# Attention projection: VectorE sums a block's squares ahead of its older work and multiplies by the norm

## The chip, the cores and the metric

The kernel runs on one core of a Trainium2 chip. Times are device microseconds of one execution; the number that counts is the median over runs. The engines of a core are TensorE (matrix products, PE in the profile; PEld are its weight loads), VectorE (DVE), ScalarE (ACT), GpSimd (POOL) and SyncE (SP), which here only issues the loads of the weights. Each works through its own list of instructions in order and waits for the others by semaphores.

## The reference, cut to what matters

The kernel computes two transformer blocks on 256 positions of 1024 features. The second block begins with a windowed attention with sinks. The change touches its input projection: after the product with `w_in`, every head of 64 features of the queries and keys is divided by its root mean square, multiplied by a gain and rotated in its first 16 features.

```python
def rms_norm_2(x, gain):
    xf = x.astype(jnp.float32)
    y = xf * lax.rsqrt(jnp.mean(xf * xf, axis=-1, keepdims=True) + EPS)
    return (y * gain.astype(jnp.float32)).astype(x.dtype)

def swa_sink_attention(u, w_in, q_gain, k_gain, sinks, w_out, cos, sin):
    qkv = u @ w_in
    q = qkv[..., :ATTN_Q_DIM].reshape(B, S, ATTN_HEADS, hd)                       # 16 heads of 64
    k = qkv[..., ATTN_Q_DIM:ATTN_Q_DIM + ATTN_KV_DIM].reshape(B, S, hkv, hd)      # 4 heads of 64
    v = qkv[..., ATTN_Q_DIM + ATTN_KV_DIM:].reshape(B, S, hkv, hd)
    q = partial_rope_2(rms_norm_2(q, q_gain), cos, sin)
    k = partial_rope_2(rms_norm_2(k, k_gain), cos, sin)
    ...
```

## The kernel before

Every product with a weight matrix is made in three passes, of numbers split into a rounded part and a rest (`w_hi`, `w_lo`; `aT_hi`, `aT_lo`). The weights come as items of 128 x 2048 numbers into three slots: SyncE loads an item (`raw`), ScalarE rounds it to `w_hi` (line 982), VectorE subtracts to get `w_lo` (line 1482), and both engines call this `split(i)`. ScalarE may round item i only when TensorE has finished item i − 2, so the slots and the order of these calls tie the three engines together.

The attention's projection has 1536 columns, six items, here called blocks 0 to 5: four of queries, one of keys, one of values. For block p the engines do this, each in a hand-written loop `attention_projection` (`p` is its pass):

- TensorE multiplies block p (line 417, 48 products) and, from p = 2 on, transposes the two head pairs of block p − 2 (`turn_heads`, line 546) when they are rotated (`heads_ready`). Behind block 5 it transposes blocks 3 and 4, and then the attention's scores begin (line 580).
- ScalarE copies block p from its bank into `proj` (line 1081, both halves of the positions at once), squares it into a buffer of its own (line 1130; not block 5), rounds the weight item three ahead (`split`, line 982), and copies the transposed heads of block p − 2 (line 1088).
- VectorE, in pass p: if p > 0, waits for `head_normed`, multiplies block p − 1 by the gain (line 1687) and rotates it (`rope`: four small products, line 1615, a difference, line 1617, and a sum, line 1618, which reports `heads_ready`). Then, if p < 5, it waits for the squares of block p, sums them over each head (line 1692) and turns the sums into mean plus epsilon (line 1694, `head_sums`). Then it splits the weight item three ahead (line 1482).
- GpSimd, for p = 0 to 4, waits for `head_sums`, takes the power −0.5 of the 8 values in each of the 128 rows (line 1386) and multiplies block p by them (line 1388, `head_normed`).

On VectorE `link` makes the next instruction wait until this one has written. Nothing reorders the work: what stands ahead in an engine's list runs ahead.

## Time and profile before

| | us |
|---|---|
| median of 3 runs (1584.69 to 1585.42) | 1584.78 |
| span of the profiled execution | 1581.8 |
| TensorE busy | 1480.5 |
| VectorE busy | 961.3 |
| ScalarE busy | 697.3 |
| GpSimd busy | 173.4 |
| attention projection: first product to last transposes' start | 603.5 to 649.4 |
| attention behind it | 649.4 to 703.5 |

The profile is one execution; its times count from the start of the span. Its span is 3.0 us shorter than the median of the runs. In the rows below a timeline row gives start, duration, engine, line, operation, tiles and, in brackets, how long the engine was idle before it and what released it. A row can stand for several instructions of one line (x4).

### The profile page before, as it was taken

Reading aid. Unit: us, or ns where it says so; the run is one execution under the profiler, and the core shown is the slowest. Engines: PE = TensorE matmul, PEld = TensorE weight load, DVE = VectorE, ACT = ScalarE, POOL = GpSimd, SP = SyncE. Lnnn points to the kernel's source line nnn. Section 1 sums busy time; section 2 is a strip of 40 time slices with the busy share of each in tenths; the row PEclk is TensorE's granted clock in tenths of the full one; section 3 lists DMA queues with packets and bytes.
Section 4 is the critical chain, followed back from the end, with each engine's and each line's share of the span. In section 5 each row is a group of like instructions: output and inputs, shape, how many; then the busy total and the mean of one; then the engine's idle time right before and its main releaser. Section 6 shows DMA issues by size and latency. Waiting matters only on the chain.

```text
span 1581.8 us, 26209 instructions
## 1 busy us (share of the span) xinstructions
PE 1480.5 (94%) x10681; PEld 1381.7 (87%) x10688; DVE 961.3 (61%) x1402; ACT 697.3 (44%) x1008; POOL 173.4 (11%) x137
## 2 busy tenths in 40 slices
PE   6999979989899998799999989998999998899998
PEld 6999979857899988568999979998899898899998
DVE  5555556655655555545666667985566565576665
ACT  5434444454434445444444445762233234444443
POOL 0000010000000004200000000205255440000000
PEclk9999989979999998679999999999999999999999
DMA  6655535402355553203545543440010013355452
GB/s 262 217 186 189 183 126 214 160 1 79 130 190 182 183 190 109 97 1 125 196 169 183 205 160 131 140 162 23 28 54 21 34 54 107 134 174 199 174 182 96
DMA packets 30318, 215.30 MB, mean 136 GB/s; under 512 B 3488, under 2 KB 3616, under 8 KB 4768
## 3 DMA queue, kind: packets, MB, share of 16 engines
q1 hardware_dynamic: 29808, 212.59, 37.9%
q0 software_dynamic: 432, 1.57, 0.3%
q8 instruction: 60, 0.98, 0.2%
q14 instruction: 18, 0.15, 0.0%
HBM read 213.10 MB, written 1.05 MB: 135 GB/s over the span
## 4 chain that ended last, share of the span: by engine, by line
PE 86%; DVE 7%; POOL 3%; ACT 2%; issue 1%; DMA 0%; SPq 0%; DVEq 0%; POOLq 0%; ACTq 0%
PE bank L417 68%; PE bank L888 3%; PE bank L875 3%; PE bank L580 2%; PE bank L884 2%; PE bank L592 1%; PE bank L621 1%; POOL stat L1386 1%; DVE arena L1941 1%; POOL stat L1357 1%; DVE w_lo L1482 1%; DVE aT_lo L1503 1%; PE bank L433 1%; PE bank L844 1%; DVE arena L1826 1%
## 5 line engine op out<-in xcount | busy, mean ns | idle before, releaser
L1482 DVE TENSOR_TENSOR w_lo<-raw,w_hi 128x2048 fp32r<-128x2048 f32 x192 | 439.8, 2291 | 232.2 <-ACT w_hi L982 232.2
L417 PE MATMUL bank<-aT_hi,w_hi 128*128 128x256 f32 x1728 | 494.8, 286 | 3.8 <-DVE aT_lo L1503 3.8
L417 PE MATMUL bank<-aT_lo,w_hi 128*128 128x256 f32 x1728 | 492.7, 285 | 0.0
L417 PE MATMUL bank<-aT_hi,w_lo 128*128 128x256 f32 x1728 | 492.6, 285 | 0.0
L982 ACT ACTIVATE w_hi<-raw 128x2048 fp32r<-128x2048 f32 x192 | 366.8, 1911 | 137.0 <-PE bank L417 133.6
L417 PEld LDWEIGHTS bank<-aT_hi,w_hi 128*128 128x128 f32 x1728 | 335.7, 194 | 7.0 <-issue 4.3
L417 PEld LDWEIGHTS bank<-aT_lo,w_hi 128*128 128x128 f32 x1728 | 335.7, 194 | 1.5
L417 PEld LDWEIGHTS bank<-aT_hi,w_lo 128*128 128x128 f32 x1728 | 335.3, 194 | 0.0
L417 PE MATMUL bank<-w_hi,aT_hi 128*128 128x256 f32 x592 | 174.7, 295 | 3.8 <-DVE hT_lo L1503 2.3
L417 PE MATMUL bank<-w_hi,hT_hi 128*128 128x512 f32 (+2 forms) x464 | 171.1, 369 | 1.9 <-DVE hT_lo L1597 1.9
L417 PE MATMUL bank<-w_hi,hT_lo 128*128 128x512 f32 (+2 forms) x464 | 170.7, 368 | 0.0
L417 PE MATMUL bank<-w_hi,aT_lo 128*128 128x256 f32 x592 | 170.4, 288 | 0.0
L417 PE MATMUL bank<-w_lo,aT_hi 128*128 128x256 f32 x592 | 170.3, 288 | 0.0
L417 PE MATMUL bank<-w_lo,hT_hi 128*128 128x512 f32 (+2 forms) x464 | 170.2, 367 | 0.0
L417 PEld LDWEIGHTS bank<-w_hi,aT_hi 128*128 128x128 f32 x592 | 116.7, 197 | 6.0 <-issue 5.6
L1357 POOL TENSOR_TENSOR stat<-stat 128x1 f32<-128x1 f32 (+1 forms) x22 | 15.8, 720 | 936.2 <-DVE stat L1537 417.2
L417 PEld LDWEIGHTS bank<-w_hi,aT_lo 128*128 128x128 f32 x592 | 116.7, 197 | 0.1
L417 PEld LDWEIGHTS bank<-w_lo,aT_hi 128*128 128x128 f32 x592 | 116.5, 197 | 0.0
L417 PEld LDWEIGHTS bank<-w_hi,hT_hi 128*128 128x128 f32 (+1 forms) x464 | 84.9, 183 | 15.8 <-DVE w_lo L1482 2.3
L417 PEld LDWEIGHTS bank<-w_lo,hT_hi 128*128 128x128 f32 (+1 forms) x464 | 84.8, 183 | 15.0
L417 PEld LDWEIGHTS bank<-w_hi,hT_lo 128*128 128x128 f32 (+1 forms) x464 | 85.0, 183 | 13.1
L1042 ACT ACTIVATE arena<-bank,par 128x256 f32<-128x256 f32 x48 | 27.1, 565 | 127.0 <-PE bank L417 127.0
(280 smaller groups left out, 1764.9 us busy)
## 6 DMA issues: line engine op xcount, KB each, us to landing
raw<-weights SPq DMA_DIRECT2D x199, 1024.0 KB, 4.9
post_gain<-post_gains POOLq DMA_DIRECT2D x3, 512.0 KB, 4.3
residual<-x SPq DMA_DIRECT2D x2, 512.0 KB, 4.0
out<-residual SPq DMA_DIRECT2D x2, 512.0 KB, 2.6
con<-consts SPq DMA_DIRECT2D x1, 872.0 KB, 11.5
par<-params SPq DMA_DIRECT2D x1, 837.0 KB, 7.5
con<-consts SPq DMA_DIRECT2D x1, 64.0 KB, 6.4
pos_i<-positions SPq DMA_DIRECT2D x1, 1.0 KB, 7.5
```

The costliest lines, as they stand in the source:

```text
L417: last = nc.tensor.matmul(to, lhsT, rhs, start=start and n == 0, stop=stop and n == 2)
L433: return nc.tensor.transpose(to, source[:, t, 128 * k:128 * k + 128], ident)
L580: last = nc.tensor.matmul(to[:, width * c:width * c + width], heads[rows, q, 128 * t:128 * t + 128], heads[rows, k, 0:width], start=False, ...
L592: last = nc.tensor.transpose(bank[6][:, 128 * b:128 * b + 128], expo[:, n % 3, 128 * b:128 * b + 128], ident)
L621: last = nc.tensor.matmul(to, proj[:, kt, v:v + 64], both[:, :, kt, :], start=starts and kt == 0, stop=ends and kt == t)
L875: last = nc.tensor.matmul(bank[4 * t][:, col[c]], level[t][n % 2][:, col[c]], inv[t][:, col[c]], start=True, stop=True)
L884: last = nc.tensor.matmul(bank[4 * t + 2][:, col[c]], inv_T[t][:, col[c]], prod[t][:, col[c]], start=True, stop=True)
L888: last = nc.tensor.matmul(bank[4 * t + 1][:, col[c]], prod[t][:, col[c]], inv_T[t][:, col[c]], start=True, stop=True)
L982: nc.scalar.activation(w_hi[:, i % 3, :], raw[:, i % 3, :], ACT.Copy).then_inc(w_hi_done, 1)
L1042: nc.scalar.activation(f_gate[:, f % 2, :], gate, ACT.Identity, scale=at_tile(tap, f, q, 2), bias=at_tile(bias, f, q))\
L1357: nc.gpsimd.tensor_tensor(result, value, half[:, 0:1].broadcast_to(result.shape), ALU.pow)\
L1482: nc.vector.tensor_tensor(w_lo[:, i % 3, :], raw[:, i % 3, :], w_hi[:, i % 3, :].bitcast(f32), ALU.subtract).then_inc(w_lo_done, 1)
```

## The change

VectorE's loop is put into another order. In pass p it first sums the squares of block p, then splits the weight item three ahead, and then does the work on block p − 1: gain, wait for `head_normed`, multiplication by the norm, rotation. The multiplication by the norm is new on VectorE; GpSimd loses it and its own link, and reports `head_normed` after the power.

```diff
@@ gpsimd, norm_heads
                     r = head_rstd[:, 8 * p:8 * p + 8]
-                    link(nc.gpsimd.tensor_tensor(r, r, half[:, 0:1].broadcast_to(r.shape), ALU.pow))
-                    v = proj[:, :, 256 * p:256 * p + 256].rearrange("p t (h d) -> p t h d", d=64)
-                    nc.gpsimd.tensor_tensor(v, v, spread(r.rearrange("p (t h) -> p t h", t=2), 64, 3), ALU.mult)\
+                    nc.gpsimd.tensor_tensor(r, r, half[:, 0:1].broadcast_to(r.shape), ALU.pow)\
                         .then_inc(head_normed, 1)
@@ vector, attention_projection
                 for p in range(6):
-                    if p:
-
-                        dve.wait_ge(head_normed, p)
-                        v = proj[:, :, 256 * p - 256:256 * p].rearrange("p t (h d) -> p t h d", d=64)
-                        gain = P("qk_gain")[:, 64 * (p == 5):64 * (p == 5) + 64]
-                        link(nc.vector.tensor_tensor(v, v, spread(spread(gain, 4, 1), 2, 1), ALU.mult))
-                        rope(p - 1, cos_sin[:, 0:2, :], cos_sin[:, 2:4, :])
                     if p < 5:
                         ...
                         nc.vector.tensor_scalar(r, r, 1.0 / 64, EPS, ALU.mult, ALU.add).then_inc(head_sums, 1)
                     split(FIRST["att_in"] + p + 3)
+                    if p:
+
+                        r = head_rstd[:, 8 * p - 8:8 * p].rearrange("p (t h) -> p t h", t=2)
+                        v = proj[:, :, 256 * p - 256:256 * p].rearrange("p t (h d) -> p t h d", d=64)
+                        gain = P("qk_gain")[:, 64 * (p == 5):64 * (p == 5) + 64]
+                        link(nc.vector.tensor_tensor(v, v, spread(spread(gain, 4, 1), 2, 1), ALU.mult))
+                        dve.wait_ge(head_normed, p)
+                        link(nc.vector.tensor_tensor(v, v, spread(r, 64, 3), ALU.mult))
+                        rope(p - 1, cos_sin[:, 0:2, :], cos_sin[:, 2:4, :])
```

VectorE's list before, from the split of pass 0 to the split of pass 1; the name behind "waits" is the semaphore, L1482 the split, L1687 the gain, L1615 to L1618 the rotation, L1692 and L1694 the sum and the mean:

```order
L1482 TENSOR_TENSOR w_lo<-raw,w_hi 128x2048 [waits w_hi_done]
L1687 TENSOR_TENSOR arena<-arena,par 128x2x256 [waits head_normed]
L1615 TENSOR_TENSOR arena<-arena,stat 128x64 [waits dve_step]
L1615 TENSOR_TENSOR arena<-arena,stat 128x64 x3
L1617 TENSOR_TENSOR arena<-arena 128x2x4x8 [waits dve_step]
L1618 TENSOR_TENSOR arena<-arena 128x2x4x8
L1692 TENSOR_REDUCE stat<-arena 128x8 [waits head_squares]
L1694 TENSOR_SCALAR stat<-stat 128x8 [waits dve_step]
L1482 TENSOR_TENSOR w_lo<-raw,w_hi 128x2048 [waits w_hi_done]
```

The same stretch of the changed kernel, to the end of the rotation of block 0; lines have moved by two or more (L1480 is the split, L1683 and L1685 sum and mean, L1692 the gain, L1694 the norm, L1613 to L1616 the rotation):

```order
L1480 TENSOR_TENSOR w_lo<-raw,w_hi 128x2048 [waits w_hi_done]
L1683 TENSOR_REDUCE stat<-arena 128x8 [waits head_squares]
L1685 TENSOR_SCALAR stat<-stat 128x8 [waits dve_step]
L1480 TENSOR_TENSOR w_lo<-raw,w_hi 128x2048 [waits w_hi_done]
L1692 TENSOR_TENSOR arena<-arena,par 128x2x256
L1694 TENSOR_TENSOR arena<-arena,stat 128x2x256 [waits head_normed,dve_step]
L1613 TENSOR_TENSOR arena<-arena,stat 128x64 [waits dve_step]
L1613 TENSOR_TENSOR arena<-arena,stat 128x64 x3
L1615 TENSOR_TENSOR arena<-arena 128x2x4x8 [waits dve_step]
L1616 TENSOR_TENSOR arena<-arena 128x2x4x8
```

The rotation of block 0 has moved behind the sum of block 1 and behind the split of pass 1, with that split's wait for ScalarE.

At the end of the loop VectorE's list before runs from the last sum and mean over the last rotation to the split and the attention's first maximum (L1704):

```order
L1694 TENSOR_SCALAR stat<-stat 128x8 [waits dve_step]
L1482 TENSOR_TENSOR w_lo<-raw,w_hi 128x2048 [waits w_hi_done]
L1687 TENSOR_TENSOR arena<-arena,par 128x2x256 [waits head_normed]
L1615 TENSOR_TENSOR arena<-arena,stat 128x64 [waits dve_step]
L1615 TENSOR_TENSOR arena<-arena,stat 128x64 x3
L1617 TENSOR_TENSOR arena<-arena 128x2x4x8 [waits dve_step]
L1618 TENSOR_TENSOR arena<-arena 128x2x4x8
L1482 TENSOR_TENSOR w_lo<-raw,w_hi 128x2048 [waits w_hi_done]
L1704 TENSOR_REDUCE stat<-bank 128x4 [waits scores_ready]
```

The end of the loop in the changed kernel, from the last split on:

```order
L1480 TENSOR_TENSOR w_lo<-raw,w_hi 128x2048 [waits w_hi_done]
L1692 TENSOR_TENSOR arena<-arena,par 128x2x256
L1694 TENSOR_TENSOR arena<-arena,stat 128x2x256 [waits head_normed,dve_step]
L1613 TENSOR_TENSOR arena<-arena,stat 128x64 [waits dve_step]
L1613 TENSOR_TENSOR arena<-arena,stat 128x64 x3
L1615 TENSOR_TENSOR arena<-arena 128x2x4x8 [waits dve_step]
L1616 TENSOR_TENSOR arena<-arena 128x2x4x8
L1704 TENSOR_REDUCE stat<-bank 128x4 [waits scores_ready]
```

The last split has moved from behind the last rotation to ahead of it. The lists of TensorE and ScalarE are the same in both kernels.

## Rows read from the trace of the kernel before

**Rows 1.** The chain that ended last: its shares by engine, whole span.
```profile
PE 86%; DVE 7%; POOL 3%; ACT 2%; issue 1%; DMA 0%; SPq 0%; DVEq 0%; POOLq 0%; ACTq 0%
```

**Rows 2.** Waits, 600 to 690 us: who waited for whom, total us, times, longest.
```profile
DVE arena L1687 <- POOL arena L1388: 11.5, 5, 2.7
...
PE bank L546 <- DVE arena L1618: 7.1, 2, 6.7
```

**Rows 3.** Timeline of GpSimd, 613 to 626 us: start, duration, instruction, idle before.
```profile
613.83 1.65 POOL L1386 TENSOR_TENSOR stat<-stat 128x8 f32<-128x8 f32 x1 [14.06 <-DVE stat L1694]
...
620.52 3.70 POOL L1386 TENSOR_TENSOR stat<-stat 128x8 f32<-128x8 f32 x1 [2.67 <-DVE stat L1694]
624.30 1.04 POOL L1388 TENSOR_TENSOR arena<-arena,stat 128x512 f32<-128x512 f32 x1
```

**Rows 4.** Timeline of VectorE, 614 to 623 us, and a softmax normalisation at 660.
```profile
614.66 2.29 DVE L1482 TENSOR_TENSOR w_lo<-raw,w_hi 128x2048 fp32r<-128x2048 f32 x1 [0.91 <-ACT w_hi L982]
617.89 0.69 DVE L1687 TENSOR_TENSOR arena<-arena,par 128x512 f32<-128x512 f32 x1 [0.94 <-POOL arena L1388]
618.62 0.63 DVE L1615 TENSOR_TENSOR arena<-arena,stat 128x64 f32<-128x64 f32 x4
...
619.42 0.22 DVE L1618 TENSOR_TENSOR arena<-arena 128x64 f32<-128x64 f32 x1
619.56 0.68 DVE L1692 TENSOR_REDUCE stat<-arena 128x8 f32<-128x512 f32 x1
...
620.43 2.29 DVE L1482 TENSOR_TENSOR w_lo<-raw,w_hi 128x2048 fp32r<-128x2048 f32 x1
...
660.33 0.69 DVE L1732 TENSOR_TENSOR arena<-arena,stat 128x512 f32<-128x512 f32 x1
```

**Rows 5.** Timeline of ScalarE: copies (L1081) and roundings (L982) of the projection.
```profile
617.33 0.60 ACT L1081 ACTIVATE arena<-bank 128x512 f32<-128x512 f32 x1 [2.70 <-PE bank L417]
...
618.50 1.90 ACT L982 ACTIVATE w_hi<-raw 128x2048 fp32r<-128x2048 f32 x1
623.08 0.60 ACT L1081 ACTIVATE arena<-bank 128x512 f32<-128x512 f32 x1 [2.69 <-PE bank L417]
...
629.27 0.60 ACT L1081 ACTIVATE arena<-bank 128x512 f32<-128x512 f32 x1 [2.64 <-PE bank L417]
...
641.64 0.60 ACT L1081 ACTIVATE arena<-bank 128x512 f32<-128x512 f32 x1 [2.63 <-PE bank L417]
642.13 1.90 ACT L982 ACTIVATE w_hi<-raw 128x2048 fp32r<-128x2048 f32 x1
```

**Rows 6.** Timeline of TensorE: first and last transposes of the projection's heads.
```profile
622.89 0.60 PE L546 MATMUL bank<-con,arena 128*128 128x128 f32 x4
...
649.37 1.11 PE L546 MATMUL bank<-con,arena 128*128 128x128 f32 x4 [6.74 <-DVE arena L1618]
```

**Rows 7.** TensorE idle elsewhere; then stretches: busy us (count) by engine, PEclk, DMA.
```profile
936.02 0.47 PE L417 MATMUL bank<-w_hi,hT_hi 128*128 128x512 f32 x1 [1.89 <-DVE hT_lo L1597]
...
979.54 0.62 PE L814 MATMUL bank<-stat,con 128*128 128x16 f32 x4 [2.05 <-DVE stat L1875]
...
1066.15 0.69 PE L776 MATMUL bank<-con,arena 128*128 128x128 f32 x2 [2.67 <-DVE arena L1835]
...
936.00:938.00 2.00, 1.98 (x9) 1.65 (x10) 1.89 (x1) 0.08 (x1) 0.00 (x0) 1.00 0.62 143
...
981.00:983.50 2.50, 2.50 (x14) 2.50 (x13) 2.46 (x5) 2.47 (x4) 0.00 (x0) 0.50 0.27 108
983.50:986.00 2.50, 2.50 (x22) 2.50 (x22) 2.47 (x4) 1.05 (x2) 0.00 (x0) 0.97 0.37 46
...
1069.00:1072.00 3.00, 3.00 (x16) 3.00 (x15) 0.06 (x1) 0.00 (x0) 0.00 (x0) 0.50 0.26 109
```

**Rows 8.** The same view of the attention: two stretches, columns as above.
```profile
649.30:690.00 40.70, 36.49 (x112) 22.34 (x116) 18.86 (x53) 16.62 (x69) 0.00 (x0) 0.50 0.08 27
690.00:703.00 13.00, 12.90 (x62) 7.20 (x60) 7.11 (x22) 6.79 (x22) 0.00 (x0) 1.00 0.00 0
```

## Prediction

> **What bounds the kernel now.** I read the chain that ended last first, because it says on which engine a microsecond counts. TensorE holds 86% of it, VectorE 7%, GpSimd 3% [rows 1]. The GpSimd and VectorE shares come from places where TensorE stands still. The second view, the waits from 600 to 690 us, shows such a place in the stage that the change touches: TensorE's transposes of the heads wait 6.7 us, once, for the last rotary addition on VectorE, and VectorE's gain multiplication waits 11.5 us in all for GpSimd's norm multiplication [rows 2]. So the stage has two speeds. TensorE projects a block of 256 columns in 5.75 us (the copies at 617.33 and 623.08), or in 6.19 us where it also transposes a pair of heads (623.08 to 629.27) [rows 5]. The chain squares, sum, power, norm, gain, rotation takes longer: GpSimd's power starts at 620.52, runs for 3.70 us, and its multiplication adds 1.04 us [rows 3]. VectorE falls back from block to block, but TensorE doesn't feel that until its sixth block is done: it transposes block p − 2 behind block p, and the first transposes, at 622.89, start without a wait [rows 6]. All the delay is collected at the end, where the transposes start at 649.37 after 6.74 us of idleness [rows 6].
>
> **The schedule that the change makes.** I call C(p) the start of ScalarE's copy of block p; before, C(1) is 617.33, C(2) 623.08, C(3) 629.27 and C(5) 641.64 [rows 5]. The transposes behind a block start 0.19 us before its copy (622.89 against 623.08) [rows 5, 6]. The new loop body is: sum of squares, split of a weight item, and only then gain, norm and rotation of the block before. The point that decides is the split. It waits for ScalarE's rounded half of the item, and ScalarE makes that half only after it has copied and squared the block which TensorE has just finished. Before, the rotation of block p − 1 stood ahead of this wait; now it stands behind it.
>
> From C(p) on, the rotation of block p − 1 is ready after these steps, if VectorE is free: the rounding starts 1.17 us after the copy (618.50 against 617.33) and takes 1.90 us [rows 5]; the split follows 0.03 us later (620.43) and takes 2.29 us; 0.03 us of handing over; the gain takes 0.73 us (617.89 to 618.62); the norm 0.73 us; the rotation 1.02 us (from 618.62 to the end of its last addition, 619.42 + 0.22) [rows 4]. The sum is 7.90 us. The norm multiplication on VectorE is the one operation that this stage did not have. The nearest row is the softmax normalisation, of the same tiles and size, 0.69 us [rows 4]; with the hand-over of the gain that is 0.73 us. The end below is the rotation's 0.63 us for four small multiplications, the end above GpSimd's 1.04 us [rows 3, 4]. I take the nearest row; the ends move each term below by −0.1 to +0.35 us.
>
> Block 2: TensorE wants to transpose block 0 at 622.89; the rotation is ready at 617.33 + 7.90 = 625.23. **A stall of 2.34 us** that was not there. Block 3: C(3) moves to 629.27 + 2.34 = 631.61, the transposes are wanted at 631.42. VectorE, free at 625.2, needs 0.87 us for sum and mean (619.56 to 620.43) [rows 4], gets the rounded half at 623.08 + 3.07 = 626.15, splits until 628.47, and with 2.51 us more (0.03 + 0.73 + 0.73 + 1.02) is ready at 630.98: no stall, 0.44 us to spare. Block 4: C(4) is 631.61 + 6.19 = 637.80, wanted at 637.61, ready at 631.61 + 7.90 = 639.51: **a stall of 1.90 us**. Block 5: C(5) is 641.64 + 2.34 + 1.90 = 645.88, wanted at 645.69, ready at about 645.70 by the steps of block 3: no stall, and nothing to spare.
>
> **The last rotation.** The sixth pass has no squares, but it still splits first. Rounding starts 0.49 us after the copy (642.13 against 641.64) [rows 5], then 1.90 + 0.03 + 2.29 + 2.51 us: ready 7.22 us after C(5). Before, the transposes came 7.73 us after C(5) (649.37 against 641.64) [rows 5, 6]. This is all that the change gains: 0.51 us. GpSimd's long power and its multiplication have indeed left the path, but a split that waits for ScalarE has taken their place. What is freed behind the rotation is worth nothing: VectorE's next instruction is the maximum of scores that TensorE only makes behind these transposes.
>
> **What costs nothing.** The five powers stay on GpSimd. The first is done at 615.48 (613.83 + 1.65) [rows 3] and is now asked for at about 623.4; the cover is the split and the gain of the next pass, and without it a power would cost up to its 3.70 us. The gain no longer waits for GpSimd. The wait for the power now stands in front of the norm, with the rotation and the next block's sum queued behind it, and it has been met by then. The splits that free the weight slots end no later, relative to the transposes, than before, so no load moves onto the path.
>
> **TensorE's clock.** The stalls break a dense stretch, and this has a price of its own. The row at 936.02 shows 1.89 us of idleness, after which the granted clock stays at 1.00 (2.4 GHz). The row at 979.54 shows 2.05 us, and the next matmuls run at 0.50, 1.2 GHz (14 of them in 2.5 us, where the following 2.5 us hold 22); the one at 1066.15 shows 2.67 us, and the clock is at 0.50 as late as 1072 [rows 7]. Counted like these rows, which take the tail of the last matmul (0.15 us) off, my stalls are 2.2 and 1.75 us: the first lies beyond the row that lost the clock, the second under the row that kept it. So I take one fall. Its size, by the 979.54 row: 2.5 × (22 − 14) / 22 = 0.9 us of matmuls and about 0.7 us for the 1.46 us of small products from 979.54 to 981 ahead of them, 1.6 us. The ends are 0 and 2.9 us (half of the 5.85 us from 1066.15 to 1072).
>
> **Sum**: 2.34 + 1.90 − 0.51 + 1.6 = +5.3 us. The profiled execution spans 1581.8 us, 3.0 us less than the median of 1584.78; the difference lies around the program, and the change doesn't touch it. 1584.78 + 5.3 = **1590.1 us**, 0.34% slower.
>
> **A rule weighed against the trace.** The first row of GpSimd shows a power from 613.83 to 615.48 [rows 3]; VectorE's split starts inside it, at 614.66, and takes 2.29 us, as long as the split at 620.43, which began ahead of a power [rows 4]. So a power under way did not hold the split up, while the power that began after a split took 3.70 us instead of 1.65. The Trainium skill, page "SBUF — State Buffer", section "Who interferes with whom", says that the pair of ports which VectorE and GpSimd share is locked by whichever instruction is issued first, and that the other "fully blocks". The trace agrees with it for the power behind a split and not for the split behind a power.
>
> **The rivals.**
> (a) The clock stays up in both stalls: 1588.5 us. For it: the 936.02 row is only 0.3 us shorter than my first stall. 20%.
> (b) It falls in both, or falls once for as long as behind 1066.15: 1591.4 to 1594. For it: the second stall is only 0.14 us short of the 936.02 row. 17%.
> (c) TensorE never waits, because VectorE keeps up better than I think: then only the 0.51 us at the end is left, 1584.3 us, no difference that can be told. It decides at a rotation that is ready 5.6 us after C(p) instead of 7.90; I find no row that is 2.3 us too long. 7%.
> (d) The other side, not slower: in the attention behind the transposes, TensorE runs at 0.50 from 649.3 to 690 and has 112 matmuls recorded there, 2.75 in a microsecond; from 690 to 703 it runs at 1.00 with 4.77 [rows 8]. Shifted in time, the clock could return earlier. A microsecond that changes sides is worth 1 − 2.75/4.77 = 0.42 us, so from 12.5 us earlier on the whole loss is paid back (1584.8); 20 us earlier would give 1581.7. Against it: 40 us at the same level, with the clock not once back, is no accident of a moment. 10%. The clock returning later costs 0.73 us for each microsecond, up to 9.5 us, 1599.6: 3%.
> (e) A power under way holds the split up. Two stalls would grow by some 0.8 us (the rest of a power that begins 0.8 us ahead of the split), both would then lose the clock: 1590.1 + 1.6 + 1.6 = 1593.3. The trace speaks against it, 3%. This is the rule named above.
> My forecast, one fall: 40%.
>
> **How the numbers follow.** A difference of 0.2%, 3.2 us, is about the least that a measurement of this kernel can tell from none, so "the same" is 1581.6 to 1587.9. Faster is the best part of (d): 5%. The same is (c), the middle of (d), and a little of (a), where a cheaper norm would bring 1588.5 under the bound: 15%. Slower: 80%. The range is 1586 to 1594.5: it leaves out (c), most of (d) and the late clock, and takes in the ends of the norm's cost.
>
> **What would show it.** In the profile after, two waits of TensorE's transposes for VectorE's rotation, of 2.2 and 1.75 us, behind blocks 2 and 4, and none behind block 3; a last wait of nearly the old length, 6.7 us, with its transposes at about 653 (655 with the clock's loss). VectorE's split directly ahead of each gain, its start released by ScalarE's rounding in the passes 1, 3 and 5. GpSimd: five powers and no multiplication. The granted clock at 0.50 for some 3 us after the first stall. The prediction is wrong if the transposes behind block 2 start without a wait, or if the attention's stretch at 0.50 has another length than about 40 us.

## The result and the profile after

The changed kernel takes 1591.79 us (median of six runs, 1586.30 to 1592.46), the kernel before, run beside it, 1584.93 us (1584.29 to 1586.99). The ratio is 1.0032, with a 95% interval of 1.0018 to 1.0046: slower by about a third of a per cent. By this ratio, which goes by all runs, that is 5 us; the two medians lie 6.9 us apart. The forecast was 1590.1 us, slower by 0.34%, within 1586.0 to 1594.5.

The profiled execution of the changed kernel happens to be the shortest of its six: its span is 1584.5 us, 2.7 us more than the 1581.8 us of the trace of before. So stage and remainder have to be told apart below.

The chain that ended last (engine and share) has hardly moved against [rows 1]: GpSimd falls from 3% to 1%, ScalarE rises from 2% to 3%.

```profile
PE 86%; DVE 7%; ACT 3%; issue 2%; POOL 1%; DMA 0%; SPq 0%; DVEq 0%; ACTq 0%
```

The waits from 600 to 690 us (who waited for whom, total us, times, longest), to be held against [rows 2]:

```profile
POOL stat L1386 <- DVE stat L1685: 35.5, 5, 14.0
...
PE bank L546 <- DVE arena L1616: 10.6, 3, 6.8
...
DVE w_lo L1480 <- ACT w_hi L982: 7.2, 7, 2.7
```

VectorE's 11.5 us of waiting for GpSimd's multiplication are gone, and TensorE was not helped by it: its waits for the rotation grew from 7.1 us to 10.6 us. Where they stand, TensorE's timeline shows (start, duration, instruction, idle before and its releaser). These are all its transposes of heads in the stage:

```profile
624.76 1.11 PE L546 MATMUL bank<-con,arena 128*128 128x128 f32 x4 [2.12 <-DVE arena L1616]
...
632.56 0.60 PE L546 MATMUL bank<-con,arena 128*128 128x128 f32 x4
...
640.59 0.66 PE L546 MATMUL bank<-con,arena 128*128 128x128 f32 x4 [1.68 <-DVE arena L1616]
...
646.84 0.60 PE L546 MATMUL bank<-con,arena 128*128 128x128 f32 x4
654.20 1.11 PE L546 MATMUL bank<-con,arena 128*128 128x128 f32 x4 [6.76 <-DVE arena L1616]
```

Behind block 2 TensorE now waits 2.12 us and behind block 4 1.68 us; behind blocks 3 and 5 it does not wait; and at the end it waits 6.76 us, where it waited 6.74 us in [rows 6]. VectorE's timeline of the pass that makes the first of these waits shows what stands ahead of the rotation of block 0:

```profile
620.03 2.29 DVE L1480 TENSOR_TENSOR w_lo<-raw,w_hi 128x2048 fp32r<-128x2048 f32 x1 [0.91 <-ACT w_hi L982]
622.24 0.68 DVE L1692 TENSOR_TENSOR arena<-arena,par 128x512 f32<-128x512 f32 x1
622.95 0.69 DVE L1694 TENSOR_TENSOR arena<-arena,stat 128x512 f32<-128x512 f32 x1
623.68 0.63 DVE L1613 TENSOR_TENSOR arena<-arena,stat 128x64 f32<-128x64 f32 x4
624.35 0.23 DVE L1615 TENSOR_TENSOR arena<-arena 128x64 f32<-128x64 f32 x1
624.49 0.22 DVE L1616 TENSOR_TENSOR arena<-arena 128x64 f32<-128x64 f32 x1
```

The row to read is the first: VectorE stood idle for 0.91 us ahead of the split, until ScalarE's rounding (L982) released it. Gain, norm and rotation follow without a gap, GpSimd's power is not waited for, and TensorE's transposes start 0.05 us behind the last addition (624.71 to 624.76). The last pass has the same form, with the longest wait of VectorE for ScalarE in the stage:

```profile
649.47 2.29 DVE L1480 TENSOR_TENSOR w_lo<-raw,w_hi 128x2048 fp32r<-128x2048 f32 x1 [2.75 <-ACT w_hi L982]
...
653.93 0.22 DVE L1616 TENSOR_TENSOR arena<-arena 128x64 f32<-128x64 f32 x1
```

GpSimd has five powers of 1.63 to 1.65 us and no multiplication; in [rows 3] the second power took 3.70 us. This is its timeline of the first two:

```profile
613.43 1.65 POOL L1386 TENSOR_TENSOR stat<-stat 128x8 f32<-128x8 f32 x1 [14.03 <-DVE stat L1685]
619.20 1.64 POOL L1386 TENSOR_TENSOR stat<-stat 128x8 f32<-128x8 f32 x1 [4.11 <-DVE stat L1685]
```

The first stall had a second price. In the next rows each stretch has its length, the busy time of TensorE, its weight loads, VectorE, ScalarE and GpSimd with counts, then the granted clock, DMA share and GB/s. Behind the stall the clock falls to 1.2 GHz (0.50 from 624.8 to 628.2), and the stretch from 626 to 630 us holds 27 matmuls, where one at full clock holds 36. In the attention behind the stage the clock stays at 0.50 up to 699.9 us, for 45.7 us from the last transposes on; in [rows 8] it was 40.7 us.

```profile
622.00:626.00 4.00, 1.88 (x12) 1.68 (x11) 3.60 (x12) 3.12 (x4) 0.41 (x1) 0.85 0.62 213
626.00:630.00 4.00, 4.00 (x27) 4.00 (x27) 3.93 (x7) 0.50 (x1) 1.22 (x1) 0.72 0.34 90
630.00:634.00 4.00, 4.00 (x36) 4.00 (x35) 0.42 (x3) 1.21 (x3) 0.00 (x0) 1.00 0.54 225
...
654.00:699.90 45.90, 41.56 (x125) 24.81 (x129) 18.73 (x59) 18.24 (x75) 0.00 (x0) 0.50 0.04 18
```

### The profile page after: what moved, and what is told of

The parts are those of the page before. It is cut to its first block, busy times and chain, and to the rows that moved or that the text cites. A ratio compares the mean times of both kernels' runs of the same rounds, so it can differ in the third digit from the quotient of the medians.

```text
span 1584.5 us, 26214 instructions
## 1 busy us (share of the span) xinstructions
PE 1480.6 (93%) x10681; PEld 1380.0 (87%) x10688; DVE 964.8 (61%) x1407; ACT 697.6 (44%) x1008; POOL 158.8 (10%) x132
## 4 chain that ended last, share of the span: by engine, by line
PE 86%; DVE 7%; ACT 3%; issue 2%; POOL 1%; DMA 0%; SPq 0%; DVEq 0%; ACTq 0%
PE bank L417 67%; PE bank L875 3%; PE bank L888 3%; PE bank L580 3%; PE bank L884 2%; PE bank L592 1%; PE bank L621 1%; ACT w_hi L982 1%; DVE w_lo L1480 1%; DVE arena L1941 1%; PE bank L433 1%; POOL stat L1357 1%; DVE aT_lo L1501 1%; ACT aT_hi L1000 1%; DVE arena L1826 0%
## 5 line engine op out<-in xcount | busy, mean ns | idle before, releaser
L1480 DVE TENSOR_TENSOR w_lo<-raw,w_hi 128x2048 fp32r<-128x2048 f32 x192 | 439.8, 2291 | 236.2 <-ACT w_hi L982 236.2
L982 ACT ACTIVATE w_hi<-raw 128x2048 fp32r<-128x2048 f32 x192 | 366.7, 1911 | 135.0 <-PE bank L417 131.7
L1446 POOL TENSOR_TENSOR arena<-xn,con 128x512 f32<-128x512 f32 x56 | 78.4, 1428 | 41.5 <-PE bank L875 29.5
## 6 DMA issues: line engine op xcount, KB each, us to landing
con<-consts SPq DMA_DIRECT2D x1, 872.0 KB, 11.5
```

The costliest lines, as they stand in the source:

```text
L982: nc.scalar.activation(w_hi[:, i % 3, :], raw[:, i % 3, :], ACT.Copy).then_inc(w_hi_done, 1)
L1446: nc.gpsimd.tensor_tensor(level[t][n % 2].rearrange("p (h d) -> p h d", h=4), low_T[t].rearrange("p (h d) -> p h d", h=4), spread(levels[: ...
L1480: nc.vector.tensor_tensor(w_lo[:, i % 3, :], raw[:, i % 3, :], w_hi[:, i % 3, :].bitcast(f32), ALU.subtract).then_inc(w_lo_done, 1)
```

## The experiments

**How they are read.** The prediction adds up times inside one stage of 50 us, and a whole run also contains what TensorE's clock does in the other 1530 us. So each trace is cut at four marks, which are rows in it: the first matmul of the norm that begins the block of this attention (599.14 in the trace of before); the copy C(1) of block 1; the last transposes of heads; and the first matmul of the norm behind the attention (729.68 there). The column "stage" is the time from C(1) to the last transposes, and it is what the change can act on directly; with the stretch up to C(1) it was 50.23 us before.

| kernel | ratio to before [95%] | start to first mark | first mark to C(1) | stage | attention | rest of span | span |
|---|---|---|---|---|---|---|---|
| before | | 599.14 | 18.19 | 32.04 | 80.31 | 852.1 | 1581.8 |
| before, again | 1.0000 [0.9991, 1.0009] | 599.10 | 18.18 | 32.05 | 80.31 | 852.7 | 1582.3 |
| after | 1.0032 [1.0018, 1.0046] | 598.77 | 18.16 | 37.27 | 82.64 | 847.7 | 1584.5 |
| after, again | 1.0037 [1.0023, 1.0051] | 606.43 | 16.24 | 35.73 | 79.80 | 852.1 | 1590.3 |
| split behind the rotation | 0.9987 [0.9978, 0.9996] | 599.39 | 18.22 | 27.37 | 82.27 | 852.0 | 1579.3 |
| norm moved alone | 0.9942 [0.9924, 0.9959] | 600.63 | 18.12 | 25.98 | 79.69 | 852.5 | 1576.9 |
| order changed alone | 1.0023 [1.0010, 1.0036] | 606.37 | 16.23 | 35.23 | 80.06 | 851.8 | 1589.7 |
| last rotation first | 0.9977 [0.9966, 0.9988] | 599.02 | 18.17 | 32.23 | 80.86 | 847.6 | 1577.9 |
| stalls filled | 0.9992 [0.9974, 1.0010] | 600.79 | 18.13 | 35.72 | 75.45 | 849.7 | 1579.8 |
| two splits later | 0.9928 [0.9903, 0.9953] | 603.66 | 16.24 | 25.16 | 80.51 | 854.7 | 1580.3 |
| splits behind heads | 0.9931 [0.9918, 0.9944] | 600.73 | 18.15 | 25.14 | 77.56 | 852.1 | 1573.7 |
| splits behind heads, again | 0.9933 [0.9916, 0.9951] | 603.76 | 16.25 | 25.15 | 80.85 | 847.4 | 1573.4 |

The ratios come from all runs, the other columns from the one profiled execution of each. Read down the columns: two traces of one kernel agree in the stage to 0.01 us (before; splits behind heads), and where they do not (after), the clock fell in one of them. The attention moves between 75.5 and 82.6 us and the first mark by 7.7 us, though TensorE's instruction list is the same there.

**Both kernels again.** No edit. The theory said that the schedule of waits is exact and the clock's share of the loss is not.

> The changed kernel once more, to see whether its projection does the same in every execution. I measure it by one interval: from the start of the transposes of the normalised rows (the 7.46 us wait ahead of the projection) to the start of the last transposes of heads. It is 50.23 us in the trace of before and 55.43 us in that of the changed kernel. Theory A (the split, with its wait for ScalarE, stands ahead of the rotation): 55.4 us again, with the same two stalls of 2.1 and 1.7 us idle and a last wait of 6.8 us; the difference between runs at 1586 and runs at 1592 us then comes from behind the projection, from how long TensorE's clock stays at half there. Theory B (the stalls themselves come and go): the interval differs by some 5 us from one profile to the next.

> The kernel before once more, for a second trace of it. Theory A (the differences between executions lie in how long TensorE's clock stays at half outside of the changed stage, and the schedule of the stage is fixed): from the copy of block 1 to the last transposes it takes 32.0 us again, whatever the clock does elsewhere; mean granted clock and span go together, about 3 us of span for each 0.002 of the mean clock. Theory B (the stage itself varies from execution to execution): the 32.0 us come out more than 0.3 us differently.

Measured for the changed kernel: 1591.23 us (1586.59 to 1594.76), ratio 1.0037. Its waits are the same to the hundredth, and this time the clock stays at 2.4 GHz behind the first stall. TensorE's transposes and the stretch behind the stall:

```profile
630.50 0.66 PE L546 MATMUL bank<-con,arena 128*128 128x128 f32 x4 [2.12 <-DVE arena L1616]
...
644.79 0.66 PE L546 MATMUL bank<-con,arena 128*128 128x128 f32 x4 [1.68 <-DVE arena L1616]
...
658.40 1.12 PE L546 MATMUL bank<-con,arena 128*128 128x128 f32 x4 [6.76 <-DVE arena L1616]
```

```profile
630.00:634.00 4.00, 3.50 (x30) 3.50 (x31) 3.66 (x7) 1.97 (x2) 1.64 (x1) 1.00 0.58 238
```

The stage is 35.73 us, 3.69 more than before; the forecast without a fall of the clock was 2.34 + 1.90 − 0.51 = 3.73. The interval in the expectation came out at 51.97 us instead of 55.4: 1.5 us is the clock fall that did not come, and 1.9 us lies ahead of the stage, where the clock came back earlier (16.24 us to C(1) instead of 18.19). That interval began too early to measure the change, and the table's begins at C(1). Yet this execution is the longer of the two, 1590.3 us, because its first mark comes 7.7 us later. The time was lost in the attention of the first block. The stretches there, of this trace and then of before:

```profile
318.00:336.00 18.00, 17.31 (x62) 11.85 (x64) 8.11 (x21) 8.84 (x36) 0.00 (x0) 0.53 0.00 0
336.00:357.00 21.00, 20.53 (x58) 11.91 (x58) 11.04 (x26) 7.55 (x26) 1.04 (x1) 0.51 0.00 1
```

```profile
318.00:336.00 18.00, 17.16 (x74) 11.78 (x74) 9.60 (x25) 10.60 (x42) 0.00 (x0) 0.72 0.00 1
336.00:357.00 21.00, 17.87 (x78) 11.58 (x79) 12.73 (x32) 9.36 (x31) 1.04 (x1) 0.84 0.00 0
```

The same 39 us of wall time hold 120 matmuls here and 152 there, at a granted clock of 0.52 against 0.78.

For the kernel before, the stage repeated at 32.05 us and the ratio to itself is 1.0000 within 0.0009. The other half of its expectation missed: between its two traces the mean clock is 0.956 instead of 0.958, and the span is 0.5 us longer, not 3.

**The split's place.** One line moves: VectorE's split goes behind the rotation, with its wait for ScalarE. If the order of split and rotation is the cause, both stalls must go; if the new norm on VectorE or the late power were, they would stay.

```diff
@@ vector, attention_projection (against the changed kernel)
-                    split(FIRST["att_in"] + p + 3)
                     if p:
                         ...
                         rope(p - 1, cos_sin[:, 0:2, :], cos_sin[:, 2:4, :])
+                    split(FIRST["att_in"] + p + 3)
```

> The changed kernel with one line moved: VectorE still sums the squares of block p first, but then does the work on block p-1, and splits the weight item last. Theory A (the split's wait is the cause): the rotation of block 0 is ready at C(1) + 2.2 + 2.5 = 4.7 us after the copy instead of 7.9, no transposes wait behind blocks 2 and 4, the last rotation no longer waits for the last rounding and the last transposes come about 4.4 us earlier than before: interval 45.8 us, median about 1580.5, clock effects of up to 3 us either way. Theory B (the norm multiplication on VectorE, five times 0.72 us, is what costs): the interval stays near that of the changed kernel, 54 to 55 us, median 1588 to 1592.

Measured: 1583.19 us (1578.47 to 1585.95), ratio 0.9987. No transposes wait in the loop, and the last wait is down from 6.76 to 2.63 us. TensorE's first and last transposes, and VectorE's timeline of the pass:

```profile
623.17 0.60 PE L546 MATMUL bank<-con,arena 128*128 128x128 f32 x4
...
644.98 0.65 PE L546 MATMUL bank<-con,arena 128*128 128x128 f32 x4 [2.63 <-DVE arena L1616]
```

```profile
619.70 0.69 DVE L1691 TENSOR_TENSOR arena<-arena,par 128x512 f32<-128x512 f32 x1
620.42 0.69 DVE L1693 TENSOR_TENSOR arena<-arena,stat 128x512 f32<-128x512 f32 x1
...
621.96 0.22 DVE L1616 TENSOR_TENSOR arena<-arena 128x64 f32<-128x64 f32 x1
622.09 2.29 DVE L1480 TENSOR_TENSOR w_lo<-raw,w_hi 128x2048 fp32r<-128x2048 f32 x1
```

The stage falls to 27.37 us, 4.67 less than before and 8.4 to 9.9 less than in the two traces of the changed kernel. That settles the cause of the stage's delay: one line, the same operations, the same powers on GpSimd. The rotation of block 0 ends 4.57 us after C(1) (622.18 − 617.61) instead of 7.78 (624.71 − 616.93). Of these 3.21 us 2.29 are the split itself and 0.91 its wait for ScalarE, so it is the place of the split that costs, more by its work than by its wait; in the last pass the wait is 2.75 us. The median was expected at 1580.5 us and came out 2.7 us higher. In the trace, of an execution of 1581.1 us, the attention lost 2 us, 82.27 us against 80.31. In the trace of before, TensorE stood still while the clock was already down, and here it works from 646 us on at that clock. The last 3.6 us before the transposes in the trace of before, and the attention of this kernel:

```profile
645.70:649.30 3.60, 0.00 (x0) 0.00 (x0) 1.67 (x8) 0.00 (x0) 1.75 (x2) 0.50 0.85 282
```

```profile
646.00:690.00 44.00, 40.24 (x120) 23.91 (x123) 19.70 (x58) 17.70 (x75) 0.00 (x0) 0.50 0.09 31
```

The stretch at 0.50 has about the same length in both (645.7 to 690 and 646 to 690); when the wait in it disappears, more of it falls on work.

**The norm alone.** The kernel before, with its order, and only the multiplication by the norm moved from GpSimd to VectorE, behind the gain, which thus no longer waits for GpSimd.

```diff
@@ vector, attention_projection (against the changed kernel)
                 for p in range(6):
-                    if p < 5:
-                        dve.wait_ge(head_squares, p + 1)
                         ...
-                    split(FIRST["att_in"] + p + 3)
                     if p:
                         ...
                         rope(p - 1, cos_sin[:, 0:2, :], cos_sin[:, 2:4, :])
+                    if p < 5:
+                        dve.wait_ge(head_squares, p + 1)
                         ...
+                    split(FIRST["att_in"] + p + 3)
```

> One part of the change alone: GpSimd keeps only the power and VectorE multiplies by the norm, but VectorE's loop stands in the old order (work on block p-1, then the sum of block p, then the split). Theory A: the old order never made TensorE wait in the loop, and the chain of a block falls from 7.4 to about 6.4 us (GpSimd's 1.04 us and a hand-over leave it, and the gain runs beside the power); the last transposes come about 4 us earlier than before: interval 46 us, median about 1581. Theory B (the multiplication on VectorE costs): 3.6 us later than before, interval 53.8, median 1588.

Measured: 1578.20 us (1570.21 to 1578.74), ratio 0.9942. The stage is 25.98 us, 6.06 less than before, and the interval 44.10 us instead of the expected 46. The step that was missed is on GpSimd: I had expected its power to be stretched by the split, as in [rows 3]. But VectorE, no longer held up by GpSimd, now comes to its split early and waits there for ScalarE, so that the power begins ahead of the split and takes its short time. GpSimd's timeline, VectorE's, and TensorE's last transposes:

```profile
621.66 1.65 POOL L1386 TENSOR_TENSOR stat<-stat 128x8 f32<-128x8 f32 x1 [4.75 <-DVE stat L1694]
```

```profile
621.86 2.29 DVE L1480 TENSOR_TENSOR w_lo<-raw,w_hi 128x2048 fp32r<-128x2048 f32 x1 [0.28 <-ACT w_hi L982]
```

```profile
644.73 0.66 PE L546 MATMUL bank<-con,arena 128*128 128x128 f32 x4 [1.24 <-DVE arena L1616]
```

So the half of the change that moves the norm shortens the stage by 6 us, and the other half turns that into a loss.

**The order alone.** VectorE's new order, with the multiplication left on GpSimd.

```diff
@@ gpsimd, norm_heads (against the changed kernel)
-                    nc.gpsimd.tensor_tensor(r, r, half[:, 0:1].broadcast_to(r.shape), ALU.pow)\
+                    link(nc.gpsimd.tensor_tensor(r, r, half[:, 0:1].broadcast_to(r.shape), ALU.pow))
+                    v = proj[:, :, 256 * p:256 * p + 256].rearrange("p t (h d) -> p t h d", d=64)
+                    nc.gpsimd.tensor_tensor(v, v, spread(r.rearrange("p (t h) -> p t h", t=2), 64, 3), ALU.mult)\
                         .then_inc(head_normed, 1)
@@ vector, attention_projection
-                        r = head_rstd[:, 8 * p - 8:8 * p].rearrange("p (t h) -> p t h", t=2)
+                        dve.wait_ge(head_normed, p)
                         ...
-                        dve.wait_ge(head_normed, p)
-                        link(nc.vector.tensor_tensor(v, v, spread(r, 64, 3), ALU.mult))
```

> The other part alone: VectorE's loop in the new order (sum, split, work on block p-1), but GpSimd multiplies by the norm as before. Theory A: the rotation is ready 7.17 us after the copy instead of 7.90, so the stalls are 1.6 us behind block 2 and 1.2 us behind block 4, short enough for the clock to stay up, and the last transposes come 6.5 us after the last copy: interval 50.23 + 1.6 + 1.2 - 1.2 = 51.8 us, median about 1586.4. Theory B (the multiplication is the cost): no slower than before, interval at most 50.2, median 1585 or less.

Measured: 1590.41 us (1583.15 to 1593.75), ratio 1.0023, with a stage of 35.23 us: slower, as the cause demands, and by 4 us more than the expected 1586.4. The stalls were expected at 1.6 and 1.2 us, shorter by the norm's 0.73 us on VectorE, and this missed: they are 2.24 and 1.81 us. TensorE's first transposes, VectorE's gain and GpSimd's multiplication behind block 1:

```profile
630.56 0.66 PE L546 MATMUL bank<-con,arena 128*128 128x128 f32 x4 [2.24 <-DVE arena L1618]
```

```profile
625.70 2.29 DVE L1482 TENSOR_TENSOR w_lo<-raw,w_hi 128x2048 fp32r<-128x2048 f32 x1 [0.91 <-ACT w_hi L982]
627.91 1.53 DVE L1694 TENSOR_TENSOR arena<-arena,par 128x512 f32<-128x512 f32 x1
```

```profile
626.59 2.30 POOL L1388 TENSOR_TENSOR arena<-arena,stat 128x512 f32<-128x512 f32 x1
```

GpSimd's multiplication is issued inside the split and takes 2.30 us instead of the 1.04 us of [rows 3]; it ends at 628.89, and VectorE's gain, issued at 627.91, takes 1.53 us instead of 0.68. By these times each held the other. In the two stalls the norm on VectorE thus costs 0.73 us and saves 0.85 us of holding, nothing on balance; the 0.5 us by which this stage is shorter than 35.73 come from the last wait, 6.04 us instead of 6.76. The Trainium skill, page "SBUF — State Buffer", section "Who interferes with whom", says that VectorE and GpSimd lock a shared pair of ports against each other; these two rows agree with it.

**The last rotation first.** Only the sixth pass gets its old order back: the last rotation ahead of the last split.

```diff
@@ vector, attention_projection (against the changed kernel)
+                    if p == 5:
+                            ...
+                            rope(p - 1, cos_sin[:, 0:2, :], cos_sin[:, 2:4, :])
                     split(FIRST["att_in"] + p + 3)
-                    if p:
+                    if p and p < 5:
```

> The changed kernel with its sixth pass turned round: there VectorE works on block 4 first and splits last. The stalls behind blocks 2 and 4 stay. Theory A, by its three terms (2.34, 1.90 and the wait at the end): the last transposes come 2.5 us after those of block 3 instead of 7.4 us, and from the copy of block 1 to the last transposes it takes 35.7 - 4.9 = 30.8 us, or 32.3 where the clock falls: 0.3 to 1.2 us less than before, median about 1584 to 1585. Theory B (the two stalls alone make the loss, and the end costs nothing): 35.7 us and a median near 1591.

Measured: 1581.32 us (1579.67 to 1584.22), ratio 0.9977. The stage is 32.23 us (expected 32.3), 5.0 less than in the trace of after, with the two stalls in place (2.12 and 1.68 us). The last transposes, and the clock behind the first stall, which fell here too:

```profile
649.42 0.66 PE L546 MATMUL bank<-con,arena 128*128 128x128 f32 x4 [1.73 <-DVE arena L1616]
```

```profile
624.50:628.50 4.00, 3.48 (x17) 3.48 (x18) 3.66 (x7) 2.10 (x2) 1.63 (x1) 0.57 0.56 229
```

So the split ahead of the last rotation, with its wait, costs 5 us by itself, nearly as much as the two stalls and the clock's fall together (2.34 + 1.91 + 1.55 = 5.8). In the prediction this cost does not show, because the kernel before paid as much at this place for GpSimd. The median is 3 us lower than expected, and the run is faster than the kernel before though its stage is 0.2 us longer. In the trace the rest of the span is 4.5 us shorter (847.6 us instead of 852.1), which the edit does not touch.

**The stalls filled.** TensorE does 18 products ahead of the transposes behind block 2 and 14 behind block 4, on a free bank; nobody reads them. The waits stay, the idleness goes.

```diff
@@ tensor, attention_projection (against the changed kernel)
                     project_block(FIRST["att_in"] + p, p, 11)
+                    if p in (2, 4):
+                        if p == 4:
+                            pe.wait_ge(heads_copied, HEAD_BANKS["att_in"][1] + 1)
+                        for _n in range(18 if p == 2 else 14):
+                            nc.tensor.matmul(bank[3][:, 0:256], aT_hi[:, 0, 0:128], aT_hi[:, 1, 0:256],
+                                             start=True, stop=True)
```

> The changed kernel with work added on TensorE: behind blocks 2 and 4, ahead of the wait for the rotation, it makes 18 and 14 products of 256 columns (0.12 us each, 2.2 and 1.7 us) into the bank that the transposes then overwrite; their results are not used. So TensorE is busy in the two stalls, and no instruction comes later. I measure from ScalarE's copy of block 1 to the start of the last transposes: 32.04 us in the trace of before, 37.27 and 35.73 in the two traces of the changed kernel, of which the first lost the clock after the first stall. Theory A (3.7 us of schedule and up to 1.6 us of clock): 35.7 us in any trace, the granted clock at 1.00 from block 1 to block 5, median 1.0 to 1.6 us below that of the changed kernel (1591.2 to 1591.8). Theory B (the loss of the clock in these stalls is not what lengthens the runs): the median stays, though the interval is 35.7.

Measured: 1581.85 us (1579.50 to 1591.68), ratio 0.9992. The stage is 35.72 us, as in the trace of after whose clock stayed up, and the clock does not fall behind the filled stall:

```profile
624.00:628.00 4.00, 4.00 (x35) 3.84 (x34) 3.59 (x12) 3.28 (x4) 0.41 (x1) 1.00 0.60 207
628.00:632.00 4.00, 4.00 (x36) 4.00 (x35) 3.93 (x7) 0.23 (x1) 1.22 (x1) 1.00 0.32 107
```

That the clock's part is caused by the idleness rests on two filled stalls without a fall, which a trace of after also showed without filling; it fits and does not prove it. Both expected medians missed: the run is as fast as the kernel before, with the whole delay of 3.7 us still in its stage. So whether that delay, by itself, lengthens a whole run is not shown; the rival, that the idleness costs more through the clock outside of the stage, stands. The twelve runs lie in two groups (seven at 1579.5 to 1582.1, five at 1588.8 to 1591.7), and the profiled one, of the lower group, has the shortest attention of all, 75.45 us. Why is left open.

**Two versions without the wait.** If the split's place is the fault, the best order puts the splits behind the rotations, the last two behind the last rotation. In the second version ScalarE also rounds its last item only behind the copies of the last heads.

```diff
@@ vector, attention_projection (against the changed kernel; both versions)
-                    split(FIRST["att_in"] + p + 3)
                     if p:
                         ...
                         rope(p - 1, cos_sin[:, 0:2, :], cos_sin[:, 2:4, :])
+                    if p < 4:
+                        split(FIRST["att_in"] + p + 3)
+                split(FIRST["att_in"] + 7)
+                split(FIRST["att_in"] + 8)
@@ scalar, attention_projection (second version only)
-                    split(i + 3)
+                    if p < 5:
+                        split(i + 3)
                     ...
                 copy_heads("att_in", 4, [3, 7])
+                split(FIRST["att_in"] + 8)
```

> VectorE sums, works on block p-1 and splits last, and the splits of the passes 4 and 5 stand behind the last rotation. Theory A: the last rotation follows the one before it at once, and from the copy of block 1 to the last transposes it takes 25.3 us (27.37 in e1_split_last, 25.98 in e2_norm_only). The scores then wait for ScalarE, which still rounds an item of 1.9 us ahead of the copies of the last heads: they start about 28.4 us after the copy of block 1, as in e2_norm_only (28.1), so the median is that of e2_norm_only, 1578, and not 0.7 us better. Theory B (VectorE's last rotation bounds the stage to the end): 0.7 us below e2_norm_only.

> As e5_two_splits_later, and ScalarE too rounds its last item behind the copies of the last heads. Theory A (in e5_two_splits_later ScalarE's rounding is late): the last transposes come 25.3 us after the copy of block 1, the scores 26.5 us after it, 1.6 to 1.9 us earlier than in e5_two_splits_later; median about 1576.5. TensorE is then idle for about one microsecond at a time, so the clock may stay up into the attention; each microsecond there at full instead of half is worth 0.42 us, so anything down to 1562 is possible. Theory B (VectorE bounds): the same as e5_two_splits_later.

> The kernel of e7_splits_behind_heads once more, for its times: its five runs lay from 1573.6 to 1576.8 us, those of e5_two_splits_later, with the same median, from 1569.4 to 1585. Theory A (the schedule is 1.6 us shorter than that of e5_two_splits_later and 7.5 us shorter than before, the rest is the clock): 25.1 and 26.8 us from the copy of block 1 to the last transposes and to the scores again, median 1574 to 1578, and single runs as far apart as those of the others.

Measured: 1574.99 us (ratio 0.9928), 1575.00 us (0.9931) and, the second version again, 1576.00 us (0.9933). The stages are 25.16, 25.14 and 25.15 us, the last wait 0.42 to 0.43 us. What the second version adds is behind the stage: the first product of the scores comes 1.67 us behind the last transposes instead of 3.12. ScalarE's timeline in it shows the copies of the heads (L1088) ahead of the rounding:

```profile
643.69 0.59 ACT L1088 ACTIVATE arena<-bank 128x512 f32<-128x512 f32 x1
644.71 0.60 ACT L1088 ACTIVATE arena<-bank 128x512 f32<-128x512 f32 x1 [0.43 <-PE bank L546]
645.21 1.90 ACT L982 ACTIVATE w_hi<-raw 128x2048 fp32r<-128x2048 f32 x1
```

Stages and first products came as theory A had them; the first version's median was expected at 1578 us and is 3 us lower. Both versions take 0.7% less than the kernel before, with intervals clear of 1, and the medians do not tell one from the other.

## Why the prediction was right

**The two stalls** were the right mechanism at the right size. TensorE's idle times were forecast at 2.2 and 1.75 us, with none behind blocks 3 and 5, and are 2.12 and 1.68 us. ScalarE's copies in the second trace of after are the cleanest check, since no clock fall lies among them: C(3) follows C(2) by 8.53 us (636.95 − 628.42), which is 6.19 + 2.34; C(5) follows C(4) by 8.10 us (651.24 − 643.14), which is 6.19 + 1.91. The forecast said 2.34 and 1.90.

**The last wait** was forecast 7.22 us behind C(5) and came 7.16 us behind it in both traces (654.20 − 647.04 and 658.40 − 651.24); 0.57 us are gained against [rows 5, 6], 0.51 were forecast. That the gain is so small was the point of the sum: GpSimd's power and multiplication left the path, and the split with its wait for ScalarE took their place. The run with the last rotation first shows what that place costs, 5.0 us.

**The norm on VectorE** takes 0.69 us, 0.73 from its start to that of the rotation (622.95 to 623.68), where 0.73 was taken; the gain ahead of it takes 0.71 (622.24 to 622.95), also taken as 0.73. One reading was short: [rows 2] count two waits of TensorE for the rotation, 7.1 us, and the prediction names only the one of 6.7. The other, 0.4 us, changes none of its terms.

**One fall of the clock, 1.6 us.** In the trace of after it happened where it was forecast, and cost 1.55 us: C(3) follows C(2) by 10.08 us (632.76 − 622.68) instead of 8.53. The stage grew by 5.2 us in that trace, by the forecast 5.3. But the length of the stall does not settle this term: with the same 2.12 us the clock fell in two traces (after, last rotation first) and stayed up in the second trace of after, and with 2.24 us it stayed up in the order-alone trace. In the two that lost it the stretch from the first mark to C(1) is 18.2 us, in the two that kept it 16.2, because the clock came back earlier there; with 18.1 us and the stalls filled it was kept. Whether that decides, five traces do not show. Behind the second stall the clock stayed up in every trace, so rival (b) did not come. Rival (a), given 20%, happened in half of the traces of after, and that execution took 1592.1 us, not 1588.5: it lost more ahead of the stage than it saved in it.

**What the prediction had too small** is the attention behind the stage. It took the stretch at 0.50 for fixed. In the trace of after it lasted 45.7 us from the transposes on, instead of 40.7, and the attention 82.64 us instead of 80.31: +2.3 us, or 0.47 us for each microsecond more. That is near the 0.42 us at which rival (d) priced a microsecond that changes sides, and not the 0.73 us that it took for a later return of the clock; its 1599.6 us was thus set too far out. In the second trace of after the attention was 0.5 us shorter than before. The test named in the prediction, a stretch of another length than 40 us, thus failed in one of the two traces, by an amount that the range held; the other has 39.6 us (658.40 to 698.0).

**The rivals (c) and (e)** are excluded by the timelines: TensorE does wait, and the split of 620.03, which began inside the power of 619.20 to 620.84, was not held up (it takes 2.29 us, like the others).

**Luck, and what stays open.** The traces of after differ from that of before by +2.7 and +8.5 us of span, while the stage adds 5.2 and 3.7. In the first, the rest of the span was 4.4 us shorter than before; in the second, the part up to C(1) was 5.3 us longer. Both go with the granted clock in places that the change does not touch: behind the second mark it stood at 0.50 for about 31 us instead of 40 in the first trace, and in the second it was low in the first block's attention, as shown above. I know of nothing in the rows that decides when it falls there. Only the second trace is of an execution near the medians of after (1592.1 us; 1591.8 and 1591.2), and of its 8.5 us more lies ahead of the stage than in it. The stage was forecast by its mechanism; that the whole run came out so near 1590.1 us is in part luck. By the ratios the loss is 5 to 6 us, which fits the stage's 3.7 to 5.2, but the runs do not show that the remainder cancels. Nor do the other ratios follow their stages: against before, the split behind the rotation changed the stage by −4.7 us and the run, by its ratio, by −2.1 us, the norm alone by −6.1 and −9.2, the last rotation first by +0.2 and −3.6, the filled stalls by +3.7 and −1.3.

## What to carry to other kernels

Look at what a moved block of work puts ahead of the result that the next engine needs, its own time and the wait that it carries: here a split of 2.29 us, with a wait of 0.91 to 2.75 us for ScalarE's newest result, came to stand ahead of the rotation which TensorE needed. When a change has two parts, cost them apart: one of these was worth −6 us in its stage, both together +3.7, and the second can be dropped. And where runs spread by as much as the change is worth, compare an interval inside the trace that begins and ends next to the change, and keep the whole run for the verdict.

## What the runs showed of the hardware

- GpSimd's 128x512 multiplication and VectorE's two-input operations held each other up: the multiplication took 2.30 us instead of 1.04 behind a split, and the gain behind it 1.53 us instead of 0.68. A small power of 128x8 that was under way (619.20, 1.64 us) did not hold up a split that began inside it (620.03, 2.29 us).
- The same idleness does not always cost the clock: 2.12 us of it lost it in two traces and kept it in one.
- With unchanged instructions ahead of it, the first mark came at 598.8 to 600.8 us in eight of the twelve traces, at 603.7 in two and at 606.4 in two. In all four late ones the granted clock between 318 and 357 us, in the first block's attention, was 0.50 to 0.57; in the trace of before it was 0.72 to 0.84.
